# Modulation tiles moved around a pause's sums, and one group of adds moved from VectorE to GpSimd

## The diff under test

TensorE does six modulation tiles before the sums over `X`, three of them after the first spread; then one after every second sum, one after the last sum, and the remaining five after the second spread. The add of the second group (feature tiles 2 and 3) goes from VectorE to GpSimd, as one add of 512 columns for each tile, with a semaphore `x_added` of its own; ScalarE's squares of these tiles, the next norm, the last transposes and the spill of `X` wait for it. Two semaphores of the RWKV stage are merged into one.

```diff
+        POOLED = 1
+        NU = len(UNITS) - 1
+        KP0, KP1 = UNITS[POOLED]
...
                     for a in gap[:3]:
                         modulation(a)
                     spread_roots()
+                    for a in gap[3:6]:
+                        modulation(a)
                     if nxt is None:
                         pe.wait_ge(x_ready, NU * 2 * depth)
+                        pe.wait_ge(x_added, (KP1 - KP0) * 2 * depth)
...
                         for k in range(KT):
                             sum_squares(k)
-                            for a in gap[3 + k:4 + k]:
-                                modulation(a)
+                            if k % 2:
+                                for a in gap[6 + k // 2:7 + k // 2]:
+                                    modulation(a)
+                        for a in gap[10:11]:
+                            modulation(a)
                         spread_roots()
                         if gap:
                             turn(gap[0] // KT)
-                        for a in gap[3 + KT:]:
+                        for a in gap[11:]:
                             modulation(a)
...
                 for k in range(KT):
-                    act.wait_ge(x_ready, NU * count["x"] + unit_of[k] + 1)
+                    if KP0 <= k < KP1:
+                        act.wait_ge(x_added, (KP1 - KP0) * count["x"] + k - KP0 + 1)
+                    else:
+                        act.wait_ge(x_ready, NU * count["x"] + unit_of[k] + 1)
                     square(X[:, k, :])
...
-                for u in range(1, NU):
+                for u in range(1, len(UNITS)):
                     scale_by(u)
-                    add(u - 1)
-                add(NU - 1)
-                count["seq"] += NU + 1
+                    if u - 1 != POOLED:
+                        add(u - 1)
+                add(len(UNITS) - 1)
+                scaled_at[count["x"]] = seq0 + POOLED + 2
+                count["seq"] += len(UNITS) + 1
...
+            def add_unit(half):
+
+                pool.wait_ge(dve_seq, scaled_at[half])
+                for k in range(KP0, KP1):
+                    pool.tensor_tensor(X[:, k, 0:NP_TOK], X[:, k, 0:NP_TOK], O[:, k, 0:NP_TOK], ALU.add).then_inc(x_added, 1)
```

More of the change, by code:

```diff
@@ L304, in trunk_program @@
         UNITS = ((0, 2), (2, 4), (4, 6), (6, 7), (7, 8))
-        NU = len(UNITS)
-        unit_of = [u for u, (k0, k1) in enumerate(UNITS) for _ in range(k0, k1)]
+        POOLED = 1
+        NU = len(UNITS) - 1
+        KP0, KP1 = UNITS[POOLED]
+        unit_of = [u - (u > POOLED) for u, (k0, k1) in enumerate(UNITS) for _ in range(k0, k1)]
+        scaled_at = {}
         ITEMS = (0, 1, "s") + tuple(range(2, KT))
@@ L334, in trunk_program @@
         xd_ready, xf_ready, xh_ready, xm_ready = (sem(f"r_{n}") for n in ("d_ready", "f_ready", "h_ready", "m_ready"))
-        ur_ready, lr_tile, hd_ready, hd_split, spilled, x_back, shift_out, wkv_out = (sem(n) for n in
-            ("ur_ready", "lr_tile", "hd_ready", "hd_split", "spilled", "x_back", "shift_out", "wkv_out"))
+        ur_ready, lr_tile, hd_ready, hd_split, x_and_shift_out, x_back, x_added, wkv_out = (sem(n) for n in
+            ("ur_ready", "lr_tile", "hd_ready", "hd_split", "x_and_shift_out", "x_back", "x_added", "wkv_out"))
         mask_ready, xm_free = sem("mask_ready"), sem("r_xm_free")
@@ L1436, in project @@
                         if path == A2:
-                            act.wait_ge(spilled, 16)
+                            act.wait_ge(x_and_shift_out, 48)
                         for e in range(KT):
@@ L1461, in project @@
                         if path == KP and j == 0:
-                            act.wait_ge(shift_out, 32)
+                            act.wait_ge(x_and_shift_out, 48)
                         dst = {KP: K_, RP_: R_, VP: V_}[path]
@@ L1748, in pre_norm @@
                     dve.wait_ge(x_ready, NU * count["x"])
+                    dve.wait_ge(x_added, (KP1 - KP0) * count["x"])
                 if due(16 * count["rows"]):
@@ L2391, in rwkv @@
                 pool.wait_ge(x_ready, NU * 2 * s.layer)
-                pool.dma_start(XS, X[:]).then_inc(spilled, 16)
+                pool.wait_ge(x_added, (KP1 - KP0) * 2 * s.layer)
+                pool.dma_start(XS, X[:]).then_inc(x_and_shift_out, 16)
                 pool.wait_ge(tr_free, count["tr"] + 2)
                 count["tr"] += 2
-                pool.dma_start(o["shift_prompt"][0], SHR[0:1, :]).then_inc(shift_out, 16)
-                pool.dma_start(o["shift_sample"][0], SHR[1:, :]).then_inc(shift_out, 16)
+                pool.dma_start(o["shift_prompt"][0], SHR[0:1, :]).then_inc(x_and_shift_out, 16)
+                pool.dma_start(o["shift_sample"][0], SHR[1:, :]).then_inc(x_and_shift_out, 16)
                 pool.wait_ge(xm_ready, 6 * KT)
@@ L2450, in _ @@
                     count["tr"] += 1
+                    add_unit(2 * l)
                 if s.name == "down":
@@ L2454, in _ @@
                     rows(0, F, 0, o["ffn_conv_prompt"][l, 0], o["ffn_conv_sample"][l].rearrange("b r f -> (b r) f"))
+                    add_unit(2 * l + 1)
             pool.wait_ge(tr_free, count["tr"] + 10)
```

## What the kernel has to compute

```python
mods = einsum('bd,lde->lbe', silu(c), ada_w) + ada_b      # 6 x 1024 per layer and sequence
...
u = rmsnorm(x, norm_g[i, 0]) * (1 + sc1) + sh1
o = mixer(u)
x = x + g1 * rmsnorm(o, norm_g[i, 1])
u = rmsnorm(x, norm_g[i, 2]) * (1 + sc2) + sh2
o = conv_ffn(u)
x = x + g2 * rmsnorm(o, norm_g[i, 3])
```

## Baseline

| | |
|---|---|
| time, median of three runs | 3805.93 us |
| profiled execution | 3797.21 us, span 3795.4 us |
| TensorE busy | 3467.5 us, 91% |
| VectorE busy | 1558.0 us, 41% |
| ScalarE busy | 1284.3 us, 34% |
| GpSimd busy | 339.6 us, 9% |
| chain that ended last | PE 85%, DVE 7%, issue 3%, DMA 2%, ACT 2%, POOL 1% |

### Its profile

One profiled execution on the slowest core, in us unless ns is written; L12 is line 12 of the kernel. 1 busy time (PEld: TensorE's weight loads), 2 busy tenths in 40 slices (PEclk: granted clock), 3 DMA queues, 4 the chain that ended last, 5 costly groups with the idle time before them and its releaser, 6 DMA issues.

```text
span 3795.4 us, 76443 instructions
## 1 busy us (share of the span) xinstructions
PE 3467.5 (91%) x33328; PEld 3210.9 (85%) x33328; DVE 1558.0 (41%) x2167; ACT 1284.3 (34%) x2024; POOL 339.6 (9%) x686
## 2 busy tenths in 40 slices
PE   4998999989789989999699599898999989899996
PEld 3997999979548879999598488787999979799996
DVE  1334444241361254432634744455443244454422
ACT  2223443222452234432424332224443222344421
POOL 1000000000122000000001433200000000000000
PEclk9999999999996799999699699999999999899997
DMA  4545223443203342233442000114223353222221
GB/s 152 156 148 165 80 82 87 116 156 112 78 1 111 103 144 80 81 106 91 131 113 74 6 19 18 26 58 139 83 83 99 103 162 101 65 72 83 81 77 48
DMA packets 450247, 350.01 MB, mean 92 GB/s; under 512 B 14652, under 2 KB 417100, under 8 KB 449596
## 3 DMA queue, kind: packets, MB, share of 16 engines
q1 hardware_dynamic: 439776, 308.58, 27.3%
q0 software_dynamic: 9616, 35.34, 2.9%
q10 hardware_dynamic: 608, 2.36, 0.2%
HBM read 333.44 MB, written 12.79 MB: 91 GB/s over the span
## 4 chain that ended last, share of the span: by engine, by line
PE 85%; DVE 7%; issue 3%; DMA 2%; ACT 2%; POOL 1%; POOLq 0%; DVEq 0%; ACTq 0%
PE ps L618 60%; PE ps L960 6%; PE ps L884 3%; PE ps L886 2%; PE ps L885 2%; PE ps L684 2%; DMA raw<-in_ada_w 1%; PE ps L713 1%; PE ps L746 1%; PE ps L629 1%; PE ps L811 1%; PE ps L641 1%; PE ps L758 1%; DVE XMf L1920 1%; DVE O L1723 1%
## 5 line engine op out<-in xcount | busy, mean ns | idle before, releaser
L1672 DVE TENSOR_TENSOR SL<-raw,SH 128x1024 fp32r<-128x1024 f32 x408 | 499.9, 1226 | 1505.7 <-ACT SH L1274 1505.7
L1274 ACT ACTIVATE SH<-raw 128x1024 fp32r<-128x1024 f32 x408 | 432.4, 1060 | 1585.6 <-PE ps L618 1347.7
L618 PE MATMUL ps<-Uh,SH 128*128 128x288 f32 x3744 | 805.9, 297 | 1.6 <-DVE GP L2151 1.2
L618 PE MATMUL ps<-Ul,SH 128*128 128x288 f32 x3744 | 801.5, 296 | 0.0
L618 PE MATMUL ps<-Uh,SL 128*128 128x288 f32 x3744 | 801.4, 296 | 0.0
L618 PEld LDWEIGHTS ps<-Uh,SH 128*128 128x128 f32 x3744 | 602.2, 189 | 18.5 <-issue 16.9
L618 PEld LDWEIGHTS ps<-Uh,SL 128*128 128x128 f32 x3744 | 603.1, 189 | 0.0
L618 PEld LDWEIGHTS ps<-Ul,SH 128*128 128x128 f32 x3744 | 603.0, 189 | 0.0
L618 PE MATMUL ps<-Hh,SH 128*128 128x288 f32 x1792 | 390.9, 300 | 2.4 <-DVE Hl L1907 2.4
L618 PE MATMUL ps<-Hl,SH 128*128 128x288 f32 x1792 | 384.1, 296 | 0.0
L618 PE MATMUL ps<-Hh,SL 128*128 128x288 f32 x1792 | 384.0, 296 | 0.0
(11 more groups left out here) (405 smaller groups left out, 4667.8 us busy)
## 6 DMA issues: line engine op xcount, KB each, us to landing
raw<-in_ada_w SPq DMA_DIRECT2D x176, 512.0 KB, 4.3
raw<-in_f_w_gu SPq DMA_DIRECT2D x176, 512.0 KB, 3.8
raw<-in_f_w_down SPq DMA_DIRECT2D x64, 448.0 KB, 3.8
raw<-in_a_w_in SPq DMA_DIRECT2D x48, 512.0 KB, 5.1
raw<-in_f_w_down SPq DMA_DIRECT2D x32, 512.0 KB, 4.1
raw<-in_b_w_qkv SPq DMA_DIRECT2D x24, 512.0 KB, 4.6
raw<-in_r_w_rkv SPq DMA_DIRECT2D x24, 512.0 KB, 4.4
PRE<-in_ada_w SPq DMA_DIRECT2D x4, 2048.0 KB, 25.8
```

The source lines that it names most:

```text
L618: mm = pe.matmul(ps[:, b + h, 0:TH], w, a[:, k, h * TH:(h + 1) * TH], start=on, stop=off)
L1274: copy = lambda out, in_: act.activation(out, in_, ACT.Copy)
L1672: dve.tensor_tensor(SL[:, m.mod(2)], raw[:, n.mod(4)], SH[:, m.mod(2)].bitcast(F32), ALU.subtract)\
```

## A guess before measuring

The prediction took sums queued on TensorE behind unlanded modulation tiles to bound each pause; six pauses at 4 us give 24 us, the other pause and the end about 1 us each: 26 us, so 3780 us, range 3766 to 3794.

## Measured

Change in run time: -0.89%.

The changed kernel takes 3766.47 us (median of four runs, 3766.15 to 3771.07) against 3802.55 us for the kernel before: a ratio of 0.9911, 95% interval 0.9891 to 0.9930, so 27 to 41 us less. The profiled execution has a span of 3764.5 us.

What follows compares the result with a forecast made beforehand.

Steps and rivals of the forecast that it cites:

- What bounds a pause: Between two half layers: ready sums stand in TensorE's queue behind modulation tiles not landed, read from a 4.82 us stretch.
- How the order does it: Three tiles more in TensorE's idle time, then one before every second sum: loading waits among the sums vanish.
- At most 4 us a pause: Six pauses with modulation tiles: root some 4 us earlier each, about the most given 39.7 us of load waits; 24 us.
- The add on GpSimd: Second group's add in each pause: 1.22 us off VectorE's chain, 3.4 us on GpSimd; about 1 us each in two places.
- The tail: End of a pause: the sixteenth tile loads only after the twelfth is used; that landing, 4.97 us in the chain, stays.
- The other side: GpSimd's adds beside VectorE take about 3 us each, second-group squares late in eight places; about 3812 us, slower (0.04).

## Review

### Why the prediction was right in direction and short by a quarter

The prediction was 3780 us (3766 to 3794), 26 us of gain; measured were 3766.47 us, half a microsecond inside the lower edge of that range, and a gain of about 34 us (27 to 41). A pause is the stretch between two half layers; its first root below is that of the half that ends, its second root that of the next norm; the five ordinary pauses are those with tiles except the one before RWKV.

**What bounds a pause: right.** It said that sums whose squares are ready stand in TensorE's queue behind modulation tiles that have not landed. TensorE takes its matmuls in program order, so a tile that waits for its load holds up every sum behind it. Before, TensorE waited 18.7 us for loads among the sums of six pauses; in the changed kernel nothing. The new order alone, with every add left on VectorE, takes 3765.49 us (ratio 0.9906, interval 0.9888 to 0.9923), as much as the whole change: the main cause of the gain is that tiles, above all those that have yet to land, no longer stand ahead of the sums. In the five ordinary pauses the second root comes 15.1 us after the first where it came after 20.0 us. The Trainium skill, TensorE: Matmul & The Clock Gate, Part 3, The mechanism, says that matmuls start and end in program order without reordering; the traces agree: in the second pause of the kernel before, sums whose squares were ready came only after tiles for whose loads TensorE had waited 2.23 us. The 4.82 us from which the prediction read the wait are the time from that load's issue to its landing; TensorE worked for part of it.

**How the order does it: right, and both halves are needed.** It said that three tiles used while VectorE adds free buffers, so that the next tiles load in time, and that a tile after every second sum only keeps the sums free. With the three tiles taken out of the idle time the kernel took 3806.50 us: the eight tiles after the spread then waited for their loads, 4.2 us in the second pause, and the next stage's first product came 32.1 us after the first root (30.0 us before). With the three tiles kept but a tile after each sum it took 3798.56 us: the last sum again stood behind a load. Either half alone gives nothing that can be measured.

**What it did not see: TensorE's own time among the sums.** With the old order and half the bytes to load (3783.55 us), no sum of the second pause waits for a load, and the root still comes 2.3 us later than in the changed kernel with the same halved loads (17.59 against 15.26 us). After the idle time the granted clock is 0.50, the lower level, and a tile takes 0.85 us and a sum 0.48 us; seven tiles ahead of the last sum are then a chain of their own. The new order has three there. It hardly gave the clock back: in the five microseconds from the first sum on, the mean granted clock of the five pauses was 0.62 before and 0.64 in the changed kernel. So of the 4.9 us by which the root comes sooner, 2.4 us go away with half of the bytes, about 0.5 us is the add on GpSimd, 0.5 us are load waits that half the bytes left, and the other 1.5 us lie with TensorE's work taken out of the sums' way. ScalarE has a share in that, not measured apart: in the old order a copy that waits for a tile stood ahead of its last two squares and kept it idle for 0.8 to 1.7 us a pause, in the new order for almost none. What the lower clock alone costs was not tried.

**At most 4 us a pause: the step that failed.** It took one pause's 4 us for all six and held it for the most, since TensorE waits only 39.7 us in all for these loads. That sum bounds nothing: after the change TensorE still waits 38.9 us for them, and the kernel is 34 us faster. What counted was where a wait stood, ahead of a sum or in idle time. That the 4 us fit the pause it was worked out for, where 4.04 us were measured (18.87 to 14.83 us from root to root), is in part luck: it gave 1.2 us to VectorE's earlier end and 2.9 us to a shorter way from there to the root; measured were 0.55 us and 3.5 us.

By the start of VectorE's split of the third weight tile of the next stage (the point by which a pause's gain reaches that stage), five pauses gave 4.5 us each, near the 4 us; the pause before RWKV gave 10.0 us. There the root comes 6.5 us sooner and the spread behind it 8.9 us. The tokens (2,304 KB) are written out to HBM as soon as they are ready, and the tile loaded beside that came late. Chain of the kernel before in that pause:

```profile
1815.65 10.66 DMA raw<-in_ada_w
...
1826.35 1.08 PE ps L684 x8
1827.43 2.09 PE ps L641 x8
```

GpSimd's timeline of that kernel:

```profile
1816.32 0.57 POOL L2392 DMA_DIRECT2D x_spill<-X  x1 [49.12 <-DVE X L1729]
```

The write-out was issued at 1816.32 us, and the second spread (L641) stood behind the tile. In the changed kernel's timeline of TensorE the spread is ahead, and a wait of 5.96 us falls on a later tile, before work that waits for VectorE anyway:

```profile
1806.39 1.18 PE L644 MATMUL ps<-RC,ident 128*128 128x144 f32 x8 [0.32 <-DVE RC L1701]
...
1807.94 0.64 PE L687 MATMUL ps<-raw,CT 128*32 128x256 f32 x8
1814.54 2.19 PE L687 MATMUL ps<-raw,CT 128*32 128x256 f32 x16 [5.96 <-DMA raw<-in_ada_w]
```

Half the bytes in the old order do not cure this (spread 25.80 us after the first root, 25.21 before), the changed kernel does (16.35), and so does the new order alone (16.87): here it is the place of the tile, not its size. That the write-out is what delays the landing is read from the times of issue; a run without it was not made.

**The add on GpSimd: its size was wrong, and it hardly mattered.** It said 3.4 us for GpSimd's two adds (measured: 3.42 us), 1.2 us less for VectorE, and about 1 us each from that in two places, the pause without tiles and the end. VectorE's part of a pause ended only 0.55 us sooner (13.44 against 13.99 us after the first root, five pauses), the end came 0.6 us sooner, and the pause without tiles took 1.0 us longer. The add alone, with the tiles in the old order, took 3800.01 us, a ratio of 0.9999 (0.9985 to 1.0012). Beside the new order it brings the root 0.49 us sooner in the five pauses; eight such would be 4 us, which the two medians, 3766.47 with it and 3765.49 without, neither show nor exclude.

**The tail: right.** From the second root to the next stage's first product it was 10.0 us before and 10.2 us after in the five pauses; the last tile's load is still waited for there. That costs little: with half the bytes in the new order this product came 2.7 us sooner and the third split at the same time, 38.25 us against 38.27.

**The other side did not come.** It was that GpSimd's adds would take about 3 us each and hold up the squares. GpSimd's two adds took 3.42 us together, not 6 us, and no square waited long for them.

### What to carry to other kernels

In an engine that works in program order, a step that may wait for a load must not stand ahead of a step that sets the end: put such steps where the engine is idle anyway, and early enough that using them starts the next loads. Do not bound a gain by the sum of one kind of wait: here the sum stayed at 39 us while the time fell by 34 us. Read every place of a repeated pattern and not one, since one of them can be twice as dear as the others.

### What the runs showed of the hardware

In this kernel GpSimd and VectorE took turns at adds with both inputs in SBUF. VectorE's add of 1,024 columns took 1.22 us alone and 1.81 us when GpSimd's add was under way as it came up. In the second pause it started at 785.99 us, GpSimd was done at 786.71 us (783.29 + 3.42), and 1.09 us later it was done. VectorE's scalings, with one input in PSUM, kept their pace beside GpSimd: 1.81 us for two in a row, where 1.22 and 0.68 us are usual for one and they overlap by 0.09 us. GpSimd's add of 512 columns took from 1.26 us to 2.19 us, the longer ones being those that came up during one of VectorE's adds. The Trainium skill, SBUF — State Buffer, Who interferes with whom, says that a VectorE instruction with two SBUF inputs contends with a GpSimd instruction that reads SBUF; these numbers agree, and they are why moving an add of 1.22 us freed only 0.55 us.

Loads of 512 KB issued beside the write-out of 2,304 KB landed late. In the kernel before, the four issued from 0.7 us before it to 6.7 us after it took 9.9 to 13.4 us, where the median of all loads of `ada_w` was 4.3 us; in the changed kernel four took 9.6 to 10.7 us, and with half the bytes (256 KB each) in the old order four took 9.1 to 10.2 us against a median of 3.0 us. The cause is argued from these times; no run leaves the write-out away.
